# All 44 gate products of a ConvFFN on VectorE instead of half of them on GpSimd

## The edit

Every product is issued on VectorE, at the place in the order where the product of its step stood. The semaphore `p_gt` goes, and ScalarE and TensorE wait for `v_gt` alone. The order of the remaining work of each engine is as it was.

```diff
 def product_done(idx):
 
-    hf, j = divmod(idx, NJ)
-    if j % 2 == 1 and j < NJ - 1:
-        return "p_gt", 10 * hf + (j + 1) // 2
-    return "v_gt", 12 * hf + (j // 2 + 1 if j < NJ - 1 else 12)
+    return "v_gt", idx + 1
...
-                        pe.wait_ge(s["v_gt"], 12 * hf + 10)
-                        pe.wait_ge(s["p_gt"], 10 * hf + 10)
+                        pe.wait_ge(s["v_gt"], NJ * hf + 20)
                     if u[0] == "yb" and g == 0:
-                        pe.wait_ge(s["v_gt"], 12 * hf + 12)
+                        pe.wait_ge(s["v_gt"], NJ * hf + NJ)
...
-                elif u[0] == "gt" and product_done(u[1])[0] == "v_gt":
+                elif u[0] == "gt":
                     idx = u[1]
...
-                elif u[0] == "gt" and product_done(u[1])[0] == "p_gt":
-                    idx = u[1]
-                    hf, j = divmod(idx, NJ)
-                    pool.wait_ge(s["a_silu"], idx + 1)
-                    pool.wait_ge(s["v_stt"], 4 * idx + 4)
...
-                    pool.tensor_tensor(out=GT[j], in0=AC[(2 * idx) % 4], in1=AC[(2 * idx + 1) % 4], op=ALU.mult).then_inc(s["p_gt"], 1)
```

More of the change, by code:

```diff
@@ L34 @@
     "v_g", "v_norm", "v_res", "v_stt", "v_gt", "v_y",
-    "p_k", "p_cv", "p_mask", "p_fold", "p_edge0", "p_edge", "p_gt",
+    "p_k", "p_cv", "p_mask", "p_fold", "p_edge0", "p_edge",
 ]
```

## What the kernel has to compute

```python
def causal_dwconv(u, w):                       # 3 taps
    s = u.shape[1]
    up = jnp.pad(u, ((0, 0), (CONV_K - 1, 0), (0, 0)))
    y = w[0] * up[:, 0:s]
    for k in range(1, CONV_K):
        y = y + w[k] * up[:, k:k + s]
    return y
...
    h2 = rmsnorm(x, norm2_g) * (1 + sc2) + sh2
    u = causal_dwconv(h2 @ w_up, ffn_conv_w)
    u_gate, u_val = jnp.split(u, 2, axis=-1)
    y = (jax.nn.silu(u_gate) * u_val) @ w_down
    return x + g2 * y
```

## The kernel as it stood

| | |
|---|---|
| time, median of 3 runs | 1093.06 us |
| the profiled execution: its time, and the span of its slowest core (6) | 1092.12 us, 1090.5 us |
| busy share of that span: TensorE, VectorE, ScalarE, GpSimd | 81%, 53%, 43%, 19% |
| VectorE's product (L911) and GpSimd's (L1034), one each | 1.22 us, 2.36 us |
| stretch 845 to 1010 us, the up-products of the second half: TensorE busy, VectorE busy | 154.78 us, 120.19 us |
| granted clock in that stretch | 0.99 |
| stretch 637 to 671 us: TensorE busy, share of the DMA engines | 0.58 us, 0.98 |
| first matmul of the down-product (L589), first half and second half | 763.35 us, 1009.66 us |

### One profiled run, no edit

One profiled execution on the slowest core, in us unless ns is written; L12 is line 12 of the kernel. 1 busy time (PEld: TensorE's weight loads), 2 busy tenths in 40 slices (PEclk: granted clock), 3 DMA queues, 4 the chain that ended last, 5 costly groups with the idle time before them and its releaser, 6 DMA issues.

```text
span 1090.5 us, 15036 instructions; the slowest of 8 cores (1075.8 to 1090.5 us)
## 1 busy us (share of the span) xinstructions
PE 887.3 (81%) x4426; PEld 401.5 (37%) x4512; DVE 575.8 (53%) x886; ACT 464.1 (43%) x686; POOL 203.2 (19%) x268
## 2 busy tenths in 40 slices
PE   1397877677768886868889933999999999989998
PEld 1243333233333332333334411444444444434443
DVE  4568435544354424333426840778584677767432
ACT  2345345466557665657543420444420444434100
POOL 3041142024104540001001120222000122322000
PEclk9999889799999999999999976999999999999999
DMA  9993322233101110423635587344252434433142
GB/s 186 202 187 92 69 59 58 59 72 55 22 18 50 47 51 13 146 104 93 169 99 179 109 144 126 63 76 76 61 213 93 96 59 78 77 59 59 32 145 94
DMA packets 26415, 100.59 MB, mean 92 GB/s; under 512 B 2912, under 2 KB 4192, under 8 KB 25696
## 3 DMA queue, kind: packets, MB, share of 16 engines
q0 software_dynamic: 11072, 47.98, 26.3%
q1 hardware_dynamic: 15264, 51.64, 14.0%
HBM read 129.75 MB, written 16.78 MB: 134 GB/s over the span
## 4 chain that ended last, share of the span: by engine, by line
PE 58%; DMA 14%; ACT 9%; issue 9%; DVE 7%; POOL 3%; ACTq 1%; DVEq 0%; POOLq 0%; SPq 0%
PE ps L572 21%; PE ps L589 13%; DMA arena<-w_up 9%; PE ps L493 5%; PE ps L555 4%; ACT arena L674 4%; DMA arena<-w_v 4%; PE ps L541 4%; PE ps L479 3%; PE ps L525 3%; PE ps L461 3%; DVE arena L770 2%; ACT arena L703 1%; DVE arena L807 1%; POOL arena L983 1%
## 5 line engine op out<-in xcount | busy, mean ns | idle before, releaser
L572 PE MATMUL ps<-arena 128*128 128x512 bf16 x1379 | 309.9, 382 | 44.5 <-DMA arena<-w_up 42.6
L572 PEld LDWEIGHTS ps<-arena 128*128 128x128 bf16 x1408 | 137.3, 98 | 215.3 <-issue 56.6
L674 ACT ACTIVATE arena<-ps 128x1024 bf16<-128x1024 f32 (+2 forms) x160 | 138.6, 894 | 92.1 <-PE ps L525 74.8
L894 DVE SCALAR_TENSOR_TENSOR arena<-ps,arena 128x1023 f32<-128x1023 f32 x88 | 112.5, 1279 | 112.6 <-ACT arena L703 72.4
L703 ACT ACTIVATE arena<-ps,arena 128x1024 f32<-128x1024 f32 x88 | 97.5, 1111 | 131.5 <-PE ps L572 73.7
L589 PE MATMUL ps<-arena 128*128 128x512 bf16 x689 | 152.5, 379 | 0.8
L541 PE MATMUL ps<-arena 128*128 128x512 bf16 (+3 forms) x314 | 85.5, 352 | 51.0 <-ACT arena L674 28.3
L897 DVE SCALAR_TENSOR_TENSOR arena<-ps,arena 128x1022 f32<-128x1022 f32 x88 | 112.7, 1281 | 10.2 <-DVE arena L894 1.4
L589 PEld LDWEIGHTS ps<-arena 128*128 128x128 bf16 x704 | 68.5, 98 | 81.3
L493 PE MATMUL ps<-arena 128*128 128x512 bf16 x373 | 89.1, 392 | 8.3 <-DVE arena L770 3.8
L525 PE MATMUL ps<-arena 128*128 128x512 bf16 (+3 forms) x312 | 84.2, 351 | 6.0 <-DVE arena L774 4.0
(11 more groups left out here) (91 smaller groups left out, 826.6 us busy)
## 6 DMA issues: line engine op xcount, KB each, us to landing
arena<-w_up POOLq DMA_DIRECT2D x44, 512.0 KB, 5.5
arena<-x SPq DMA_DIRECT2D x32, 512.0 KB, 4.5
arena<-w_ada POOLq DMA_DIRECT2D x24, 512.0 KB, 7.4
arena<-x1d SPq DMA_DIRECT2D x24, 512.0 KB, 4.2
x1d<-arena SPq DMA_DIRECT2D x16, 512.0 KB, 3.5
out<-arena SPq DMA_DIRECT2D x16, 512.0 KB, 3.0
arena<-w_down POOLq DMA_DIRECT2D x1, 5632.0 KB, 39.0
arena<-w_out SPq DMA_DIRECT2D x8, 512.0 KB, 3.6
```

Of the source, the lines that this page charges most:

```text
L572: ins = pe.matmul(P[:, t2 * 512:(t2 + 1) * 512], UPAN[idx % 3][:, kc, gv * 128:(gv + 1) * 128], H2T[kc][:, hf * 1024 + t2 * 512:hf * 1024 ...
L674: act.activation(out=PT[i % 3][:, 0:width], in_=bank(BANK[u], 2)[:, 0:width], func=AF.Exp).then_inc(s["a_p"], 1)
L894: dve.scalar_tensor_tensor(out=ac[:, 1:1024], in0=P[:, 0:1023], scalar=pk["fcw"][:, 3 * cc + 1:3 * cc + 2], in1=ac[:, 1:1024], op0=ALU.mul ...
```

## On the chip

Slower: a run takes 1.2% more time than it did.

The changed kernel takes 1106.06 us (median of 4 runs) against 1091.97 us for the kernel before beside it: 1.0124 times as long, 95% interval 1.0097 to 1.0152. The ratios, the time of the kernel before with w_down issued early (7 of its 10 runs) and the spans of cores over several runs are of undisturbed runs only; the other times are medians over all runs. The profiled execution took 1106.67 us; its slowest core is core 4, with a span of 1105.1 us. In the rows of the changed kernel L890 and L893 are the taps, L907 the product, L699 the copy, L703 the silu, L931 the issue of a panel, L1004 that of w_down, L1012 the edge sum, L569 and L585 the up- and the down-product.

The account below looks back on a forecast made before the run. The prediction took TensorE, about 6.9 us a step, as the bound before, and the loop of product, copy and taps after. First half +7.7, second half +8.2, stall -8 gave +8 us: 1101 us, range 1093.5 to 1107 us.

Parts of the forecast that it names:

- After the change every step is such a step: Both halves: every step runs the loop product, copy, taps, 7.74 us in the first half, 8.09 us in the second.
- First half, +7.7 us behind the stall: From the restart after w_down's stall to product 19's end: ten loops, 99.9 us against 92.2 us before.
- Second half, +8.2 us: From the taps of step 24 at 865.9 us, the end comes at 1017.9 us instead of 1009.7.
- The 18 loops of the forecast: Second half, from the taps of step 24: 18 loops of 8.09 us and 6.4 us more, ending at 1017.9 us.
- the forecast's first sentence: Where the change acts, TensorE is the bound at about 6.9 us a step, and VectorE keeps up.
- The stall at w_down, -8 us: w_down's load, no longer behind GpSimd's product 5, issues 10.7 us earlier; 8 us of the 33.55 us wait is taken back.
- the +8 us of the forecast: Whole kernel: sum of +7.7 us first half, +8.2 us second half and -8 us at the stall, giving 1101 us.
- The way to "not slower": Full 10.7 us gained, TensorE's slack hides half the lag: near 1091 us; chances: within 0.5% 0.25, faster 0.05.

## Looking back

### Why the forecast of 1101 us for a measured 1106 us came out as it did

**The main cause.** The kernel is slower because ScalarE's copy of a step waits for the gate product of the step before, and VectorE's taps wait for the copy. With the product on VectorE this is one closed loop over the same engine: 5.16 us of taps, 1.21 us of product, 1.37 us of waiting for the copy, 7.74 us a step in the first half and 8.09 us with the edge sum in the second, against 6.9 us for TensorE's matmuls. With two more buffers between copy and product, and every product still on VectorE, the step went to 6.90 us and the kernel from 1106.06 to 1085.82 us. So it is the wait for a buffer, and not the load on VectorE.

**"After the change every step is such a step": right.** The forecast took one step of the kernel before that had its product on VectorE and used it for all. The loops measured after the change are 7.74 and 8.09 us, the same to the hundredth.

**First half, +7.7 us behind the stall: right.** By the medians of the eight cores 92.1 us became 99.7 us, +7.5 us.

**Second half, +8.2 us: right for the core it was read from, too small for the others.** The 18 loops of the forecast, with the steps ahead of them, make the half 173.3 us long, and all cores took 173.7 to 173.8 us. What fell short is the time that was taken off. It was that of core 6, 165.0 us, which makes +8.7 us; a typical core took 160.0 us before, which makes +13.8 us. With the second half's odd products alone put back on GpSimd the stretch was 159.8 us again and the kernel took 1092.32 us. Nor does the forecast's first sentence hold here, that TensorE's 6.9 us a step bound the kernel before: 22 such steps are 152 us. TensorE waited for w_up panels about every other step, on core 0 (158.3 us) 0.3 to 0.7 us at a time and 4.6 us in all, on core 6 up to 2.59 us at a time and 9.0 us in all. From the timelines of TensorE in the kernel before, first core 0, then core 6:

```profile
908.29 13.97 PE L572 MATMUL ps<-arena 128*128 128x512 bf16 x63 [0.68 <-DMA arena<-w_up]
922.97 13.76 PE L572 MATMUL ps<-arena 128*128 128x512 bf16 x62 [0.71 <-DMA arena<-w_up]
...
972.07 2.63 PE L572 MATMUL ps<-arena 128*128 128x512 bf16 x8 [2.59 <-DMA arena<-w_up]
```

GpSimd issues a panel only after the edge sum behind the copy; that this order is why the panels were late is argued from the order of the program, not tried. With six buffers the stretch is still 159.7 us, so what held it at 160 is not the product.

**The stall at w_down, -8 us: right.** GpSimd's program issues w_down's load behind its product of step 5. Without that product the load went out 10.8 us sooner on every core, counted from the issue of step 3's w_up panel, the last one ahead of the first product that moved, where 10.7 us had been forecast. TensorE's stall fell from 31.8 to 22.9 us, and its end, counted in the same way, came 8.9 us sooner. The load moved ahead alone, with the products left as they were, made the kernel before 0.62% faster, 6.8 us; holding it in the changed kernel until the product of step 5 was done cost 10 to 12 us.

**Not in the sum: TensorE's clock.** The forecast counted the wait for the products at the start of the first half's down-product, but not what follows it. TensorE idles 4.39 us there, and the granted clock falls behind it, on core 4 to 0.50 for 5.8 us; the down-product took 83.0 instead of 80.9 us, +2.1 us.

**The total.** The terms of a typical core are -8.9 + 7.5 + 2.1 + 13.8 = +14.5 us, and the kernel's time rose by 14.1 us. The spans of all cores are on record for 20 runs of the kernel before and for three of the changed one: the middle of the eight cores averages 1085.9 and 1099.6 us, +13.8 us, with the slowest 6.5 and 4.6 us above it. In the two profiled executions alone the middle core rose by 16.8 us (1082.3 to 1099.1), but 1.9 us of this stood there already at the issue of that panel. On core 6, from which the forecast was read, the terms are -8.7 + 7.5 + 0.8 + 8.7 = +8.3 us, close to the +8 us of the forecast; there a stall that gave 0.7 us more than assumed and a clock that cost 0.8 us cancelled, which is luck. So the forecast was some 6 us short for one reason above all: its second half was sized on a core that was an exception (5.6 us). The clock adds 2.1 us, and the stall gave back 0.9 us more than assumed.

The way to "not slower" was that the earlier issue gives its whole 10.7 us and TensorE's lead hides half of the loop's lag. It did not happen. Of the 10.8 us the stall's end gave back 8.9. The lead of four banks was used up 57 us behind the stall, and the down-product waits for the last products whatever lead the matmuls before it had.

The Trainium skill, "GPSIMD Engine Reference", section "Engine selection", advises VectorE over GpSimd for elementwise work, GpSimd being about twice as slow with two inputs. The trace agrees on the durations, 2.36 against 1.22 us, and the change follows that advice; yet the kernel lost 1.2%, because GpSimd's product ran beside the taps and VectorE's runs between them. In the kernel before, first half (L1034 is GpSimd's product, L894 and L897 the taps):

```profile
759.52 2.36 POOL L1034 TENSOR_TENSOR arena<-arena 128x1024 bf16<-128x1024 f32 x1 [8.75 <-ACT arena L707]
759.81 1.27 DVE L894 SCALAR_TENSOR_TENSOR arena<-ps,arena 128x1023 f32<-128x1023 f32 x1
761.19 1.28 DVE L897 SCALAR_TENSOR_TENSOR arena<-ps,arena 128x1022 f32<-128x1022 f32 x1
```

### What to carry to other kernels

An operation on a second engine may be slower and still the faster choice, if it stands beside a loop and not in it: before moving it, add up the loop through the buffers (who frees a tile, who waits for it, who waits for that) and compare it with the pace of the bound engine. The remedy for this loop was a deeper buffer. The Trainium skill, "Perfetto Trace Analysis", section "Optimization Strategy", says that consistent bubbles on the engine that should be full can mean too few buffers. The trace agrees: with two tiles more the bubbles of 0.69 us a step in the first half went, and the kernel was 20 us faster. Look too at what stands behind a moved instruction in its engine's program, here a 5.6 MB load, and take the size of a term from several cores, since the slowest one may be slow for a reason that the change hides.

### What the runs showed of the hardware that was not expected

TensorE's clock after a short pause. In the changed kernel TensorE idles 4.39 us ahead of the first half's down-product, and on core 4 starts it at 766.92 us:

```profile
766.92 26.72 PE L585 MATMUL ps<-arena 128*128 128x512 bf16 x110 [4.39 <-DVE arena L907]
```

Two stretches of core 4 follow. Each row has the length, the busy times of TensorE, its weight loads, VectorE, ScalarE and GpSimd with counts of records in brackets, then the granted clock, the share of the DMA engines and GB/s:

```profile
766.90:772.70 5.80, 5.78 (x14) 2.04 (x15) 4.34 (x4) 4.95 (x7) 1.12 (x4) 0.50 0.09 18
772.70:790.00 17.30, 17.30 (x81) 7.84 (x80) 4.95 (x6) 7.01 (x17) 0.00 (x0) 1.00 0.00 1
```

For 5.8 us the clock is 0.50, the lower of its two levels of 1.2 and 2.4 GHz, and 14 matmuls pass where 27 passed in 5.6 us at clock 1.00 in the kernel before. On core 1 the same pause cost less, a clock of 0.74 over the first 6 us, and the down-product took 82.4 us against 83.6 on core 4. In the kernel before and in the one with six tiles there is no pause, and the stretch takes 80.9 and 80.8 us by the medians. A pause right ahead is not the only way to a lower clock: with w_down issued early in the kernel before, core 0 starts its down-product without one, at a clock of 0.91 over the first 6 us, and takes 81.7 us. The pauses of 0.69 us a step left the clock at 1.00 (680 to 760 us on core 4 of the changed kernel).
